# An eight-core adaLN decoder layer: the order and homes of weight panels, the reads of x, part of the activation sums and the pairing of modulation panels in merge

## What was changed

- Start: `w_ada` 10 gets a home of its own (slot 7, the bytes of the squares), `w_in` 3 is asked for ahead of it, and `w_ada` 8 behind the third first panel.
- Conv part: the second `w_ada` panel of each pair goes to the scratch slot, so the ring of four slots carries the input panels and the first of each pair.
- Merge: 7 pairs of `w_ada` panels, in units 2, 4, ..., 14. The row products stand behind product 1 of the unit, the columns behind product 2; the slots of the panels of merge are fixed by a rule.
- Out: the reads of x are asked for one after the other, as the output units go, instead of in three bursts.
- Feed-forward: the second input panel of the second and third block is asked for only when product 2 of the last output unit is done. Four of the five sums of `h11+22` for the output are made inside the last input unit of the block.

```diff
@@ -25,7 +25,7 @@
 TH0 = [(0, 365), (365, 363), (728, 362)]
 TTSP = [(0, 512), (512, 512), (1024, 64)]
 NSLOT = 4
-SCR_SLOT, PAB_SLOTS, SHARED_SLOT = 4, (5, 6), 3
+SCR_SLOT, PAB_SLOTS, SHARED_SLOT, SQ_SLOT = 4, (5, 6), 3, 7
 NBANK = 6
 FFN_BLOCKS = [(0, 16), (16, 32), (32, 44)]
 LAST = len(FFN_BLOCKS) - 1
@@ -41,7 +41,8 @@
 EARLY = [(0, 0, 2), (1, 0, 3), (0, 1, 4), (1, 1, 5), (2, 0, 6), (2, 1, 7), (0, 2, 0), (1, 2, 1)]
 
 BIAS = [("bias", no) for no in range(4)]
-ROWS = list(range(16)) + BIAS + [(p, p + 1) for p in range(16, 26, 2)] + list(range(26, 40)) + [(p, p + 1) for p in range(40, 48, 2)]
+ROWS = list(range(16)) + BIAS + [(p, p + 1) for p in range(16, 48, 2)]
+GATE_PAIRS = {m: (24 + m, 25 + m) for m in range(2, 16, 2)}
 
 G_MIX, G_FFN, G_FIN, B_ADA, W_CONV, HMASK, SEL, SEL2, CPA = 0, 16, 32, 48, 144, 168, 169, 186, 220
 W_SG, W_4, CPW = 0, 1024, 1056
@@ -149,7 +150,7 @@
         self.cpb = V(R1, 43600, F32, [KC, NR])
         self.first = [V(MISC, 0, BF16, [KC, 256]), V(SCR, 0, BF16, [KC, 256]), V(X, 0, BF16, [KC, 256])]
         self.slot_home = [self.ring[:, n, :] for n in range(NSLOT)] + [V(SCR, 0, BF16, [4096])] + [
-            self.ring[:, SHARED_SLOT, 2048 * i:2048 * i + 2048] for i in range(2)]
+            self.ring[:, SHARED_SLOT, 2048 * i:2048 * i + 2048] for i in range(2)] + [V(R1, 34880, BF16, [4096])]
         self.shT = V(SCR, 8192, BF16, [KC, 32])
         self.part = V(R1, 34880, F32, [8, TH])
 
@@ -205,6 +206,7 @@
         assert len(self.act) == NF
         self.act_both = [(0, low[0], high[0][:, 0:1]), (1, low[1], high[0][:, 1:2]), (2, low[2], high[0][:, 2:4]),
                          (4, low[3][:, 0:1], high[1]), (5, low[3][:, 1:4], high[2])]
+        self.act_early, self.act_late = self.act_both[:4], self.act_both[4:]
         self.end_sqf = V(R2, 34816, F32, [2, 726])
         self.end_acc = V(R2, 40624, F32, [726])
         self.end_accb = V(R2, 43528, BF16, [726])
@@ -296,9 +298,9 @@
 
 def panel_list():
 
-    panels = [("w_ada", p) for p in range(11)] + [("w_in", 3), ("w_ada", 11), ("w_ada", 12), ("w_in", 4)]
+    panels = [("w_ada", p) for p in range(10)] + [("w_in", 3), ("w_ada", 10), ("w_ada", 11), ("w_ada", 12), ("w_in", 4)]
     panels += [("w_ada", p) for p in range(13, 16)]
-    slots = [no - 1 if what == "w_in" else no % 2 for what, no in panels]
+    slots = [SQ_SLOT if no == 10 else no - 1 if what == "w_in" else no % 2 for what, no in panels]
     ticks = {}
     ada = [16]
 
@@ -315,14 +317,12 @@
         add("w_in", i)
     for i in range(16, 20):
         add("w_in", i, 1 if i in (17, 19) else 0)
-    for m in range(16):
-        add("w_in", 20 + m)
-        add("w_pab", m)
-        if m < 14:
-            ticks[("w_in", 20 + m)] = ada[0]
-            panels.append(("w_ada", ada[0]))
-            ada[0] += 1
-    assert ada[0] == 40
+    panels += [("w_in", 20), ("w_pab", 0), ("w_in", 21)]
+    for m in range(1, 15, 2):
+        a, b = GATE_PAIRS[m + 1]
+        panels += [("w_in", 21 + m), ("w_pab", m), ("w_ada", a), ("w_ada", b), ("w_pab", m + 1), ("w_in", 22 + m)]
+    panels.append(("w_pab", 15))
+    ada[0] = 40
     for i in range(4):
         add("w_out", i, 1 if i == 3 else 0)
     for b, (j0, j1) in enumerate(FFN_BLOCKS):
@@ -335,9 +335,11 @@
             for mp in range(3):
                 add("w_fl", mp)
     assert ada[0] == 48
-    early = len(slots)
-    to_v = panels.index(("w_in", 12)) - early
-    slots += [(i if i < to_v else i + 1) % NSLOT for i in range(panels.index(("w_in", 16)) - early)]
+    ring = 0
+    for what, no in panels[len(slots):panels.index(("w_in", 16))]:
+        apart = what == "w_ada" and no % 2 == 1
+        slots.append(SCR_SLOT if apart else ring % NSLOT)
+        ring += not apart
 
     used = {n: max(i for i, slot in enumerate(slots) if slot == n) for n in range(NSLOT)}
     for i in range(len(slots), len(panels)):
@@ -349,8 +351,13 @@
             del used[SHARED_SLOT]
         if panels[i] == ("w_out", 0):
             used[SHARED_SLOT] = i - 1
-        if panels[i][0] == "w_pab":
-            n = PAB_SLOTS[panels[i][1] % 2]
+        what, no = panels[i]
+        if what == "w_pab":
+            n = PAB_SLOTS[no % 2]
+        elif what == "w_ada" and 26 <= no < 40 or what == "w_in" and no > 22:
+            of = {"w_in": ("w_ada", no + 3), "w_ada": ("w_in", no - 6)}[what]
+            n = slots[panels.index(of)]
+            used[n] = i
         else:
             n = min(used, key=lambda n: used[n])
             used[n] = i
@@ -695,6 +702,9 @@
         for s in (0, 1):
             claim(ba[s], *last_of("c22", s))
             product("p1", j, s, ba[s], K.wsum[:, 2], [K.h11_22[:, k, :] for k in range(8)], True)
+        pair = GATE_PAIRS.get(j - MERGE) if st == "m" else None
+        if pair:
+            pair_rows(pair)
         if first:
             pe.wait_ge(*K.dved.after(("h11+12", st)))
         for b in again:
@@ -709,6 +719,8 @@
         for s in (0, 1):
             pe.wait_ge(*K.dved.after(("p3+4", j, s)))
             product("p2", j, s, bc[s], w11, [K.h21_22[:, k, :] for k in range(8)])
+        if pair:
+            pair_columns(pair)
         pe.wait_ge(*K.dved.after(("w21+22", j)))
         if first:
             pe.wait_ge(*K.dved.after(("h12-22", st)))
@@ -742,7 +754,6 @@
             K.panel_end[n] = ("g", 2, 0, 2)
         else:
             seven_products(MERGE + m, "m", lambda what, s: (K.evA, (what, m, s)))
-        tick("w_in", 20 + m)
         n, pan = next_panel("w_pab", m)
         ba, bb, bc = K.banks(MERGE)
         if m == 0:
@@ -1067,6 +1078,8 @@
         else:
             ba, bb, bc = K.banks(j)
             third_product(j)
+            if m in GATE_PAIRS:
+                rows(GATE_PAIRS[m])
             if m > 1:
                 act.wait_ge(*K.dved.after(("merged", m - 2)))
             for s in (0, 1):
@@ -1605,9 +1617,10 @@
             if m == 1:
                 h_21_11("m")
             quarters_22(j)
+            if m in GATE_PAIRS:
+                pair_columns(GATE_PAIRS[m])
             if m < 15:
                 w_early(j + 1)
-        tick("w_in", 20 + m)
         for t in (0, 1, 2):
             branch(1, m, t)
         flush()
@@ -1740,7 +1753,7 @@
         scaled_last(k)
 
 
-    def seven_products(j, another):
+    def seven_products(j, another, b):
 
         _, bb, bc = K.banks(j)
         w_late(j)
@@ -1748,6 +1761,10 @@
         recombine(j, lambda s: ("gate", j, 0, s))
         if another:
             w_early(j + 1)
+        elif b < LAST:
+            for s in (0, 1):
+                dve.wait_ge(*K.evD.after(("up", j - 1, 1, s)))
+            act_sums(b, j + 1, "h11+22", "p1", K.h11_22, 0, HT, K.act_early)
         for s in (0, 1):
             dve.wait_ge(*K.full.after(("p7", j, s)))
             dve.tensor_tensor(out=K.halves(j, 0, s), in0=PS[:, bb[s], 0:QT], in1=K.g1[s], op=ALU.mult).then_inc(*K.evD.done(("up", j, 0, s)))
@@ -1755,13 +1772,13 @@
             dve.wait_ge(*K.evA.after(("gate", j, 1, s)))
             dve.tensor_tensor(out=K.halves(j, 1, s), in0=PS[:, bc[s], 0:QT], in1=K.g2[s], op=ALU.mult).then_inc(*K.evD.done(("up", j, 1, s)))
 
-    def act_sums(b, j1, what, p, home, low, high):
+    def act_sums(b, j1, what, p, home, low, high, of=None):
 
         dve.wait_ge(*K.hs_out.after("out"))
         dve.wait_ge(*K.full.after((p, j1 - 1, 1)))
-        for n, (k, lows, highs) in enumerate(K.act_both):
+        for k, lows, highs in of or K.act_both:
             ins = dve.tensor_tensor(out=home[:, k:k + lows.shape[1], :], in0=lows[:, :, low:low + HT], in1=highs[:, :, high:high + HT], op=ALU.add)
-        ins.then_inc(*K.dved.done((what, ("fo", b))))
+        ins.then_inc(*K.dved.done((what if of is not K.act_early else "early", ("fo", b))))
 
     def act_12_22(b):
 
@@ -1783,7 +1800,7 @@
         first = ("fo", b, 1)
         for s in (0, 1):
             dve.wait_ge(*K.evD.after(("up", j1 - 1, 1, s)))
-        act_sums(b, j1, "h11+22", "p1", K.h11_22, 0, HT)
+        act_sums(b, j1, "h11+22", "p1", K.h11_22, 0, HT, K.act_late)
         for m in (0, 1):
             residual(("fo", b), 80, m, 0)
         w_early(first, (0, 1))
@@ -1826,7 +1843,7 @@
     h_21_11("f")
     for b, (j0, j1) in enumerate(FFN_BLOCKS):
         for j in range(max(j0, PRODUCTS_FROM), j1):
-            seven_products(j, j + 1 < j1)
+            seven_products(j, j + 1 < j1, b)
             tick("w_fi", j)
         if b < LAST:
             first_pair(b, j1)
@@ -1874,6 +1891,11 @@
                 pool.wait_ge(*K.full.after(K.panel_end[q]))
             if K.slots[i] == SCR_SLOT and not K.earlier(i):
                 pool.wait_ge(*K.full.after(("ada", BIAS[-1])))
+            if K.slots[i] == SQ_SLOT:
+                pool.wait_ge(*K.full.after(("sq", KC - 1)))
+            for b in range(LAST):
+                if (what, no) == ("w_fi", FFN_BLOCKS[b][1] + 1):
+                    pool.wait_ge(*K.full.after(("p2", ("fo", b, 7), 1)))
             w = I[what][no]
```

(11 more changed lines are left out.)

## The computation

```python
D_MODEL, BATCH, SEQ, DEC_BATCH, DEC_SEQ, CHUNK = 2048, 4, 2048, 128, 4, 128
CONV_DIM = SG_DIM = 1024; D_FF = 5632; N_MOD = 6
def _rms(x, gain):
    return x * lax.rsqrt(jnp.mean(x * x, axis=-1, keepdims=True) + EPS) * gain
def _layer(x, c, conv_prefix, chunk, ...):
    mod = (jax.nn.silu(c) @ w_ada + b_ada).reshape(n, N_MOD, 1, D_MODEL)
    sh_m, sc_m, gt_m, sh_f, sc_f, gt_f = [mod[:, i] for i in range(N_MOD)]
    h = _rms(x, g_mix) * (1 + sc_m) + sh_m
    b_gate, c_gate, hc, u, v, ga, gb = jnp.split(h @ w_in, idx, axis=-1)
    zfull = jnp.concatenate([conv_prefix, c_gate * hc], axis=1)
    ya = b_gate * sum(w_conv[k] * zfull[:, k:k + s] for k in range(3))
    u, v = jax.nn.gelu(u), _rms(jax.nn.gelu(v), g_v)
    sp = jnp.einsum('gts,bnsgc->bntgc', jnp.tril(w_sg), vg) + b_sg   # vg: v in chunks and groups
    yb = u * sp
    merged = jax.nn.sigmoid(ga) * (ya @ w_pa) + jax.nn.sigmoid(gb) * (yb @ w_pb)
    x = x + gt_m * (merged @ w_out)
    h2 = _rms(x, g_ffn) * (1 + sc_f) + sh_f
    gate, up = jnp.split(h2 @ w_ffn_in, 2, axis=-1)
    x = x + gt_f * ((jax.nn.silu(gate) * up) @ w_ffn_out)
# outputs: _rms(x, g_final) of both groups, the new conv state, the normalised v rows of the last chunk
```

## Baseline

| | |
|---|---|
| time, median of 3 runs | 1807.43 us (1803.13 to 1812.9) |
| the profiled execution's own time | 1805.81 us |
| span of the profile (core 5, the slowest) | 1804.2 us |
| spans of the 8 cores | 1785.2 to 1804.2 us |
| mean granted TensorE clock | 0.977 to 0.989 of full speed |
| busy: TensorE | 1716.0 us (95%) |
| busy: VectorE | 987.1 us (55%) |
| busy: ScalarE | 383.3 us (21%) |
| busy share of the DMA engines, 0 to 95 us / 95 to 190 us | 0.99 / 1.00 |
| busy share of the DMA engines, 530 to 780 us (merge) | 0.68 |
| from issue to landing, median: w_ada, w_fi, w_in, xT (1088 KB) | 11.7, 10.2, 15.1, 40.6 us |

### Its profile

How to read it: one execution, slowest core, us unless ns; L and a number is a source line. 1 busy time by engine, 2 the same in 40 slices (tenths; PEclk the granted TensorE clock), 3 DMA queues, 4 the chain that set the end, 5 groups by cost and what they waited for, 6 DMA issues and landing times.

```text
span 1804.2 us, 36516 instructions; the slowest of 8 cores (1785.2 to 1804.2 us)
## 1 busy us (share of the span) xinstructions
PE 1716.0 (95%) x13528; PEld 1261.7 (70%) x13528; DVE 987.1 (55%) x2057; ACT 383.3 (21%) x784; POOL 125.7 (7%) x189
## 2 busy tenths in 40 slices
PE   3588999999999999999999999999999999999997
PEld 1355665466777777766678887887888878888764
DVE  0502722055655555444675666875666687666567
ACT  4324201322112122211531111001111100111122
POOL 0100001010000000000000000000000000000100
PEclk8699999999999999999999999999999999999998
DMA  9999798196877776494837774456454544745525
GB/s 255 160 156 159 128 144 134 24 158 112 140 125 127 129 127 123 83 220 119 141 58 135 134 169 73 73 90 147 73 92 73 95 71 75 164 73 93 83 59 199
DMA packets 55883, 216.09 MB, mean 120 GB/s; under 512 B 3808, under 2 KB 6368, under 8 KB 54048
## 3 DMA queue, kind: packets, MB, share of 16 engines
q0 software_dynamic: 45824, 174.07, 58.0%
q1 hardware_dynamic: 9456, 39.30, 6.4%
q10 hardware_dynamic: 432, 0.38, 0.1%
HBM read 374.63 MB, written 13.18 MB: 215 GB/s over the span
## 4 chain that ended last, share of the span: by engine, by line
PE 86%; DMA 11%; DVE 1%; issue 1%; ACT 0%; POOL 0%; DVEq 0%; SPq 0%; ACTq 0%; POOLq 0%
PE PS L667 50%; PE PS L398 15%; PE PS L733 7%; PE PS L803 7%; DMA ring<-w_ada 4%; DMA ring<-w_in 4%; PE PS L620 3%; PE PS L513 2%; DMA ring<-w_out 2%; DMA R<-xT 1%; PE PS L417 1%; DMA R<-h_kept 1%; PE PS L433 1%; PE PS L446 0%; DVE R L1846 0%
## 5 line engine op out<-in xcount | busy, mean ns | idle before, releaser
L667 PE MATMUL PS<-R,ring 128*128 128x272 bf16 x4124 | 495.9, 279 | 4.2 <-DMA R<-h_kept 4.1
L667 PEld LDWEIGHTS PS<-R,ring 128*128 128x128 bf16 x4124 | 403.6, 98 | 80.5 <-issue 5.0
L667 PE MATMUL PS<-R,X 128*128 128x272 bf16 x2988 | 362.8, 279 | 0.0
L667 PEld LDWEIGHTS PS<-R,X 128*128 128x128 bf16 x2988 | 291.5, 98 | 56.0 <-issue 0.6
L398 PE MATMUL PS<-R,ring 128*128 128x363 bf16 (+2 forms) x1504 | 238.6, 320 | 3.5 <-DMA ring<-w_out 1.9
L398 PEld LDWEIGHTS PS<-R,ring 128*128 128x128 bf16 x1504 | 147.3, 99 | 90.7 <-issue 8.0
L1051 ACT COPY R<-PS 128x272 f32<-128x272 f32 x142 | 54.8, 386 | 493.9 <-PE PS L667 486.9
L1513 DVE TENSOR_TENSOR X<-ring 128x1024 bf16<-128x1024 bf16 x213 | 136.4, 684 | 1.9 <-DMA ring<-w_fi 1.0
L733 PE MATMUL PS<-R,ring 128*128 128x363 bf16 (+1 forms) x768 | 123.4, 318 | 0.2 <-ACT MISC L1065 0.2
L1535 DVE TENSOR_TENSOR R<-PS,R 128x272 f32<-128x272 f32 x142 | 62.3, 441 | 95.7 <-ACT R L1051 95.1
L1555 DVE TENSOR_TENSOR PS<-R,PS 128x272 f32<-128x272 f32 x142 | 63.2, 446 | 83.2 <-ACT R L1179 60.1
(11 more groups left out here) (255 smaller groups left out, 1820.1 us busy)
## 6 DMA issues: line engine op xcount, KB each, us to landing
ring<-w_ada POOLq DMA_DIRECT2D x48, 1024.0 KB, 11.7
ring<-w_fi POOLq DMA_DIRECT2D x44, 1024.0 KB, 10.2
ring<-w_in POOLq DMA_DIRECT2D x31, 1024.0 KB, 15.1
ring<-w_fo POOLq DMA_DIRECT2D x16, 1024.0 KB, 8.6
R<-xT SPq DMA_DIRECT2D x4, 2180.0 KB, 22.6
R<-xT SPq DMA_DIRECT2D x8, 1088.0 KB, 40.6
ring<-w_pab POOLq DMA_DIRECT2D x16, 512.0 KB, 10.2
R<-h_kept SPq DMA_DIRECT2D x6, 1088.0 KB, 10.0
```

Of the source, the lines that this page charges most:

```text
L667: ins = pe.matmul(PS[:, b, 0:QT], lhsT=left[:, k, :], rhs=right[k][:, QT * s:QT * s + QT], start=first and k == 0, stop=k == 7, skip_group ...
```

## Measured

Change in run time: -0.3%.

The changed kernel takes 1800.32 us (median of 21 runs) against 1807.43 us; the ratio is 0.997, with a 95% interval of 0.9959 to 0.9981. Some of the runs were disturbed and are left out of every ratio, and a difference of medians is only rough beside it. The change is a gain of 0.3%, 5.4 us by the ratio, where 12.0 us were forecast. The profiled execution has a span of 1796.1 us on core 0, its slowest.

What follows compares the result with a forecast made beforehand. TensorE was taken to bound the kernel. Terms of 2.6, 3.5, 1.9, 1 and 4.0 us sum to 13.0, less 1 for merge panels: 12.0 off 1807.4 gives 1795.4 us, 8 times in 10 between 1788 and 1804.

Steps and rivals of the forecast that it cites:

- The kept sums: Second feed-forward block: its first units wait 4.1 us for kept sums; holding one panel back should give 3.5 us.
- The w_out panel: Out stage: spreading the reads of x should give the 1.9 us of TensorE's wait for w_out.
- v: Second v panel, released late: new slots free it about one input group earlier, winning nearly all of 2.6 us.
- The merge pairs: Merge: a pair of modulation panels costs 1.45 us in place of 2.02, so 7 pairs give 4.0 us.
- The start: Start: DMA is nearly full up to 190 us, so the early home mostly reorders the same bytes, giving 1 us.
- The activation sums: Feed-forward seams: nothing gained, as VectorE already waits 0.50 us for TensorE; TensorE's 1.7 us waits stay.
- The risk in merge: Merge: later-requested panels cost an estimated 1 us; at worst 18 us lost, about 1813 us; chance of slower 0.05.

## Looking back

### Why the prediction was too high

**The direction was right, the size was not: 12.0 us were forecast and 5.4 came, 1800.3 us in place of 1795.4.** The gain comes from the order of the first panels with the conv slots and from the pairing of modulation panels in merge. With the three late edits taken back the kernel still had a ratio of 0.9974 to the kernel before (0.996 to 0.9988), against 0.997 for the whole change. How the gain divides between the two parts, the ratios do not settle: the pairs alone gave 0.9999 (0.998 to 1.0017), the early order with the conv slots alone 0.9993 (0.998 to 1.0005). The mean span of the eight cores fell by 2.2 us with either and by 5.0 us with both. Two late terms, 3.5 us for the kept sums and 1.9 us for w_out, were worth nothing. They are 5.4 of the 6.6 us that are missing. (The two profiled executions show more, 7.3 us on the mean core; the ratio of many runs decides.)

**The kept sums (forecast 3.5 us, measured nothing).** This is the step that failed most. At each of the two seams between feed-forward blocks three reads bring the kept sums of h2 back, and TensorE waits above all for the third. It was right that these reads are late because they share the DMA with weight panels, and wrong that holding the second input panel of the next block takes the sharing away. Before (core 5), that panel was asked for 95.2 us after the start of the block's output stage and landed at 106.4 us, early in the reads (asked for at 100.3, 102.1 and 104.0 us); what met the third read was the panel after it, asked for at 108.2 us. The change asks for the second panel at 104.45 us (core 0), 0.5 us after the third read, so it is in the queue for all of that read. The first read then lands in 6.6 us in place of 10.1, but the third still takes 13.0 to 13.7 us at the first seam on the core of each pair that ends later (12.2 to 15.7 before). The mean core waited 2.0 us in the two seams before and 2.4 us after. With the hold put on the third panel instead, and released when the last kept read has landed, the third read takes 9.9 to 11.9 us there, the mean wait is 0.1 us and the kernel took 1792.6 us, ratio 0.9922 (0.9897 to 0.9946). That shows the cause: the change's hold left panels in flight beside the third read. Two things are not told apart. That run moved the hold to another panel and also let it end later, and no run held the second panel until the landing. And it moved the panels of both cores of a pair: with the change the earlier core's third read took only 9.9 to 11.6 us beside the same panels, and three of the four earlier cores did not wait, so what the neighbour adds counts too.

**The w_out panel (forecast 1.9 us, measured nothing).** Spreading the reads of x was taken to free the panel queue. Panel 3 landed 27.1 us behind the second output channel block's start after the change and 26.5 us before it. In both a read of x is outstanding all the time, and a panel and a read land together about every 10 us. What makes panel 3 late is panel 4 ahead of it in the same queue. With panel 3 asked for first and the reads of x left as in the change, it landed after 16.5 to 17.6 us, the wait is gone on all eight cores, and the stage from that block to the feed-forward takes 148.3 us on each in place of 148.3 to 152.1. The ratio of that kernel, 0.9964 (0.995 to 0.9979), can't be told from the 0.997 of the change.

**The waits were read off one core (v: forecast 2.6 us, measured 1.2 us on the mean core of the two profiles, from the conv part to the end of v).** The 2.6 us at the second v panel and the 4.1 us for kept sums are those of core 5, the slowest. The same waits on the other cores before: 1.2, 0.2, 0.2 and four times none at v; the mean of the eight is 0.5 us there, 0.9 us for w_out and 2.0 us for kept sums. The wait of the one core that was slowest in one execution is a poor measure of its term: in the next run another core is slowest, for another reason.

**The merge pairs (forecast 4.0 us, measured 3.3 us on every core).** The price of a pair was right: 1.46 us against 1.45. The 0.7 us that lack are in the first gate unit. There the row products of the first single panel took 0.62 us and hid most of a wait for ScalarE, 0.16 us of which was left; with them gone TensorE waits 0.71 us. Timeline of TensorE at the first branch, before (core 5), then after (core 0):

```profile
444.91 0.62 PE L417 MATMUL PS<-ring,MODS 128*32 128x256 bf16 x16
445.69 2.48 PE L733 MATMUL PS<-R,ring 128*128 128x363 bf16 x15 [0.16 <-ACT MISC L1065]
```

```profile
442.35 2.94 PE L745 MATMUL PS<-R,ring 128*128 128x363 bf16 x18 [0.71 <-ACT MISC L1076]
```

So the row products of one of the fourteen panels had been nearly free. With the pairs alone merge got the same 3.3 us shorter on seven cores and 2.8 us on the eighth, yet the kernel took the same time as before within the measurement. Why the slowest core showed nothing of it stays open.

**The start (forecast 1 us, measured about 3 us on the mean core of the profiles).** That the DMA is full up to 190 us is right, the busy share is still 0.99 and 0.97. Yet the order mattered. `w_in` 3 had waited behind a panel whose slot was not free, and was asked for at 116.6 us (core 5) where the change asks at 95.0 us (core 0). Four of the eight cores stood 2.0 to 2.6 us for it, a wait that the forecast left out though core 5 had it:

```profile
PE PS L513 <- DMA ring<-w_in: 2.3, 1, 2.3
```

That wait is gone from all. The rest of the 3 us is TensorE working at the full clock for longer: from `w_in` 3 to the conv part its time outside of waits fell from 44.7 to 43.1 us at a mean granted clock of 0.96 in place of 0.93. This part is not firm. In four further profiles with the same early order that time was 43.4 to 44.1 us at 0.93 to 0.94, and the start took 184.5 to 185.9 us on the mean core, against 183.9 in the profile after the change and 186.9 and 187.7 in two with the old order. So the early order gave between 1 and 4 us on the mean core, and 1.2 us of it is the wait for `w_in` 3.

**The activation sums (forecast nothing, measured nothing).** They were to bring nothing because VectorE already waited for TensorE behind them, and this held: VectorE waits 1.87 in place of 0.50 us for TensorE at the second residual, and TensorE's wait for VectorE is 1.7 us at each seam as before.

**The risk in merge (panels landing late, an estimated 1 us, 18 us at worst) did not come.** No core of the changed kernel waits for a panel in merge; its two waits there, 0.7 us for ScalarE and 0.2 us for VectorE, are the same on all eight.

**What stays open.** Moving the hold took 7.7 us off the median (1800.3 to 1792.6), while on the core of each pair that ends later the stretch with the two seams got about 4.5 us shorter (583.9 to 579.4 us from the first block's output to the third block's). The two were timed in different sessions; by the two ratios the step is 0.48%, 8.7 us, with intervals of 0.11% and 0.25% to either side. Fewer long waits on the worst core of a run fit this, but no run tells it apart from chance.

### What to carry to other kernels

Before holding back or spreading a transfer, list the issues and landings of both queues around the wait and ask which transfer is in flight while the late one is served. Here a hold on that one, until the landing it was to protect, took the wait away, and a hold on the one before it, ended near the issue, did not. A burst of issues is not a burst of service: spreading the requests left the panel's landing where it was here, as one of them was always outstanding. Read a wait on every core before it goes into a sum, and give an instruction its full price only if nothing waits behind it.

### What the runs showed of the hardware

**The cores go in pairs.** In the profiled runs one core of each pair ends later than its neighbour, 11 to 14 us after the change, and most of the DMA waits from `w_out` on fall on it. Which of the two it is changes from run to run. With the kept waits gone the difference is 6 to 9 us.

**A DMA wait can cost TensorE more than its length.** Behind the 2.6 us wait at the second v panel the granted clock of core 5 was halved for a while. Sums of stretches of the kernel before (length; TensorE, its weight loads, VectorE, ScalarE, GpSimd busy; granted clock; DMA share and GB/s):

```profile
298.00:302.00 4.00, 1.41 (x8) 0.58 (x7) 1.15 (x2) 0.00 (x0) 2.43 (x7) 1.00 0.61 116
302.40:305.80 3.40, 3.40 (x10) 1.21 (x8) 0.80 (x2) 0.00 (x0) 0.46 (x1) 0.50 1.02 158
305.90:358.00 52.10, 52.10 (x243) 23.57 (x241) 0.00 (x0) 18.28 (x30) 0.00 (x0) 1.00 0.31 50
```

A granted clock of 0.50 is 1.2 GHz, 1.00 is 2.4 GHz. The 256 matmuls of v took 57.10 us there and 55.4 us on the other seven cores, so 2.6 us of waiting cost 1.7 us more. A wait of 1.2 us at the same place on core 4 cost nothing more. In the kernel before, core 3 waited 4.8 us for kept sums and then ran at a mean clock of 0.64 for 8 us:

```profile
1229.00:1237.00 8.00, 7.16 (x42) 5.22 (x43) 3.38 (x7) 0.00 (x0) 0.00 (x0) 0.64 0.02 4
```

Its time outside of waits from the first block's output to the second's was 316.0 us against 313.35 on the cores without that wait, 2.7 us more. The length of the wait alone does not decide: after the change waits of 2.2, 2.5 and 2.9 us at the same place left this time at 313.5 us on three of the later cores, and one of 2.3 us on the fourth (core 2), behind which the granted clock fell to 0.50, came with 315.2 us. The Trainium skill, TensorE: Matmul & The Clock Gate (Part 1), states that the clock gate has these two levels and goes to the lower one when the engine has been idle; the 0.50 behind the 2.6 us wait agrees.
